# The order of VectorE's work in the expert turns of a two-layer hybrid decoder step

## The edit

On VectorE, each weight split of a turn is issued before the wait for the unit that it stood behind: the first split of a tile before the wait for the gate unit, the second before the wait for the up unit (and so before the product of gate and up, behind which it stood), and in the down units before the wait for the down unit. On ScalarE the split in the third down unit is issued before `turned` instead of after it, and on VectorE `turned` comes behind the third down split. No instruction is added or removed.

```diff
@@ ScalarE, turn
                 for m in range(KT):
+                    split_turn(it, 2 * GF + m)
                     if m == 2:
                         turned(it + 1)
-                    split_turn(it, 2 * GF + m)
@@ VectorE, turn
                 for f in range(GF):
                     af, sg = AFG[:, f % 2, :], SGG[:, f % 2, :]
+                    split_turn(it, 2 * f)
                     dve.wait_ge(sem["unit_done"], it * EU + (base + 2 * f + 1))
                     both(sg, f % 2, "sums_v")
-                    split_turn(it, 2 * f)
+                    split_turn(it, 2 * f + 1)
                     dve.wait_ge(sem["unit_done"], it * EU + (base + 2 * f + 2))
                     both(af, 2 + f % 2, "sums_v")
                     dve.wait_ge(sem["sums_v"], it * (2 * GF) + (2 * f + 2))
                     dve.wait_ge(sem["ssilu_a"], it * GF + (f + 1))
                     tt(af, af, sg, ALU.mult, "saf_v")
-                    split_turn(it, 2 * f + 1)
                     dve.wait_ge(sem["sahi_a"], it * GF + (f + 1))
                     tt(AG[:, f, 1, :], af, AG[:, f, 0, :].bitcast(F32), ALU.subtract, "sglu_v")
```

## The program it belongs to

```python
def _swiglu(h, wg, wu, wd):
    return (jax.nn.silu(h @ wg) * (h @ wu)) @ wd

def _moe(h, w_router, b_router, w_g, w_u, w_d):
    logits = (h @ w_router).astype(jnp.float32) + b_router.astype(jnp.float32)
    probs = jax.nn.softmax(logits, axis=-1)
    topv, topi = lax.top_k(probs, TOP_K)
    topv = topv / jnp.sum(topv, axis=-1, keepdims=True)
    gates = jnp.sum(jax.nn.one_hot(topi, N_EXPERTS, dtype=jnp.float32) * topv[..., None], axis=-2)
    y = jnp.zeros(h.shape, jnp.float32)
    for e in range(N_EXPERTS):
        y = y + gates[..., e:e + 1] * _swiglu(h, w_g[e], w_u[e], w_d[e]).astype(jnp.float32)
    return y.astype(h.dtype)
```

## Where the time went without the edit

| what | value |
|---|---|
| median of 3 runs | 2045.66 us (2043.82 to 2046.89) |
| profiled execution: its own time / span | 2048.75 us / 2047.1 us |
| TensorE matmuls busy | 1859.3 us (91%) |
| TensorE weight loads busy (overlaps the matmuls) | 1775.1 us (87%) |
| VectorE busy | 1181.6 us (58%) |
| ScalarE busy | 871.9 us (43%) |
| expert turns: low splits on VectorE | 240 instructions, 317.6 us |
| chain that ended last | TensorE 77%, VectorE 11%, ScalarE 5% |

### Its profile

The page is one execution under the profiler, slowest core; times in us unless marked ns, Lnnn a source line. Parts: engine busy times, 40 slices in busy tenths (PEclk is TensorE's granted clock), DMA queues, the critical chain, the costliest instruction groups (busy, mean ns, idle before and its releaser), DMA issues.

```text
span 2047.1 us, 35375 instructions
## 1 busy us (share of the span) xinstructions
PE 1859.3 (91%) x14277; PEld 1775.1 (87%) x14277; DVE 1181.6 (58%) x1755; ACT 871.9 (43%) x1304; POOL 186.1 (9%) x226
## 2 busy tenths in 40 slices
PE   4999998987999999979999989959999999999983
PEld 4989987787999999979988878849999999999973
DVE  4765444565333233356744347558788788788773
ACT  6532133544222222256222336336555556556542
POOL 2022200000200000010321001000000000000021
PEclk9999999898999999989999889979999999999995
DMA  4311021112952223222111211237778678678673
GB/s 151 91 46 34 30 74 56 37 56 73 385 217 91 81 93 112 77 65 85 40 34 33 73 56 46 68 106 243 236 249 271 216 249 274 214 250 271 215 217 84
DMA packets 74993, 271.20 MB, mean 132 GB/s; under 512 B 13728, under 2 KB 16176, under 8 KB 72832
## 3 DMA queue, kind: packets, MB, share of 16 engines
q1 hardware_dynamic: 63328, 219.77, 33.6%
q0 software_dynamic: 11552, 49.81, 7.3%
HBM read 234.22 MB, written 35.32 MB: 132 GB/s over the span
## 4 chain that ended last, share of the span: by engine, by line
PE 77%; DVE 11%; ACT 5%; issue 3%; DMA 2%; POOL 1%; SPq 0%; DVEq 0%; POOLq 0%; ACTq 0%
PE ps L647 75%; DVE sb_w_lo L2324 3%; DVE sb_s L1680 2%; ACT sb_s L1203 2%; DVE sb_afg L2360 1%; ACT sb_w_hi L1196 1%; DVE sb_s L1688 1%; DVE sb_w_lo L1677 1%; PE ps L1135 1%; DMA sb_w_raw<-in_wd 1%; ACT L1203 1%; DVE sb_h_lo L1680 0%; PE ps L1125 0%; DMA sb_rows<-rows_y,sb_token_slot 0%; DVE sb_x L1680 0%
## 5 line engine op out<-in xcount | busy, mean ns | idle before, releaser
L647 PE MATMUL ps<-sb_h_hi,sb_w_hi 128*128 128x260 f32 x1904 | 558.3, 293 | 31.6 <-DVE sb_h_lo L1680 20.8
L647 PE MATMUL ps<-sb_h_hi,sb_w_lo 128*128 128x260 f32 x1904 | 547.8, 288 | 0.0
L647 PE MATMUL ps<-sb_h_lo,sb_w_hi 128*128 128x260 f32 x1904 | 547.5, 288 | 0.0
L647 PEld LDWEIGHTS ps<-sb_h_hi,sb_w_hi 128*128 128x128 f32 x1904 | 370.0, 194 | 42.9 <-issue 24.8
L647 PE MATMUL ps<-sb_hg,sb_w_hi 128*128 128x320 f32 x1408 | 378.2, 353 | 15.2 <-DVE sb_w_lo L2324 8.4
L1614 ACT ACTIVATE sb_w_hi<-sb_w_raw 128x1024 fp32r<-128x1024 f32 (+1 forms) x241 | 276.1, 1146 | 251.6 <-PE ps L647 233.4
L1196 ACT ACTIVATE sb_w_hi<-sb_w_raw 128x1024 fp32r<-128x1024 f32 (+2 forms) x141 | 150.6, 1070 | 546.0 <-PE ps L647 545.9
L647 PEld LDWEIGHTS ps<-sb_h_lo,sb_w_hi 128*128 128x128 f32 x1904 | 369.9, 194 | 1.2 <-issue 1.0
L647 PEld LDWEIGHTS ps<-sb_h_hi,sb_w_lo 128*128 128x128 f32 x1904 | 369.4, 194 | 0.0
L1677 DVE TENSOR_TENSOR sb_w_lo<-sb_w_raw,sb_w_hi 128x1024 fp32r<-128x1024 f32 (+2 forms) x141 | 177.7, 1261 | 318.9 <-ACT sb_w_hi L1196 318.8
L647 PE MATMUL ps<-sb_hg,sb_w_lo 128*128 128x160 f32 x1408 | 331.6, 236 | 0.0
(11 more groups left out here) (282 smaller groups left out, 2432.6 us busy)
## 6 DMA issues: line engine op xcount, KB each, us to landing
sb_w_raw<-in_wgu SPq DMA_DIRECT2D x223, 512.0 KB, 4.2
sb_w_raw<-in_wd SPq DMA_DIRECT2D x80, 704.0 KB, 7.1
sb_w_raw<-in_wz SPq DMA_DIRECT2D x62, 512.0 KB, 3.5
rows_y<-sb_s POOLq DMA_DIRECT2D x16, 1280.0 KB, 33.3
sb_w_raw<-in_wo SPq DMA_DIRECT2D x16, 384.0 KB, 3.1
rows_y<-sb_x POOLq DMA_DIRECT2D x16, 320.0 KB, 5.6
sb_x<-in_xT SPq DMA_DIRECT2D x8, 260.0 KB, 5.7
rows_h<-sb_rows POOLq DMA_DIRECT2D x5, 416.0 KB, 5.1
```

The costliest lines, as they stand in the source:

```text
L647: return pe.matmul(out, lhsT, rhs, start=start, stop=stop, skip_group_check=True)
```

## Forecast, written ahead of the run

The prediction took TensorE to bound the expert turns, waiting mostly for VectorE's weight splits. It summed 2045.7 - 12 (shorter split stall) + 18 (new stall at the fifth down unit) = 2052 us, range 2036 to 2066.

## Timing with the edit

The edit cost 1.3% of the run time.

The changed kernel takes 2076.78 us (median of 4 runs, 2070.07 to 2079.62) against 2045.42 us before (4 runs, 2043.82 to 2046.89). The ratio on record is 1.0134, with a 95% interval of 1.0111 to 1.0157: 27 us slower. The profiled execution took 2070.07 us, the fastest of its four, with a span of 2068.4 us; before it was 2048.75 us with a span of 2047.1 us.

A forecast was written before the change was run, and what follows sets the result against it.

The forecast's parts named there:

- The gain of VectorE's new order: Expert turns: TensorE's stall for VectorE's weight splits falls only from 3.0 to about 1.5 us per turn, 12 us gained.
- VectorE's way from the product of gate and up to its remainder: VectorE's chain per tile: ScalarE's copy of the product now stands in it, so product to remainder takes about 0.75 us.
- its cycle for a tile: VectorE's splits, reductions and product chain: some 4.3 us against 4.14 for TensorE's two units, so VectorE falls slowly behind.
- The new pause: TensorE's fifth down unit waits for the third's bank to be reduced: about 2.3 us, 18 us in eight turns.
- The reduction of the third down unit: On VectorE, behind the conversion chain (4.6 us before), which starts one unit later: done 5.1 us after that unit's end.
- The way to the faster side: Splits' stall vanishes wholly (24 us), conversion's costs at most 16: about 2038 us; chance of faster by over 0.2%: 0.18.
- the splits' stall: TensorE's waits for VectorE's weight splits in the expert turns: 24.2 us in 65 waits, 3.0 us per turn.

## Review

### Why the prediction was right in direction and wrong in size

It forecast 2052 us, slower, with a range of 2036 to 2066; measured were 2076.78 us, by the ratio 27 us above the kernel before. The main cause of the outcome is ScalarE's new order in the third down unit: the high split, which must wait for that unit's end, stands ahead of the conversion of the next turn's tokens. With that order alone put back the kernel takes 2039.16 us and is faster than before (ratio 0.9953, 0.9935 to 0.9972); with that order alone in the kernel before it takes 2097.47 us (1.0219, 1.0179 to 1.0259).

- *The gain of VectorE's new order, forecast as 12 us.* Right in kind, a little high: 0.47%, some 9.6 us, by the run with ScalarE's order put back. VectorE's way from the product of gate and up to its remainder (the product less ScalarE's high copy) took 0.73 us (0.75 forecast), and its cycle for a tile 4.24 us (4.3 forecast; 4.46 in the kernel before), more than TensorE's 4.14 for the same tile. So VectorE does fall behind, and the weight loads' waits for low splits went from 24.2 us to 14, a saving of 1.3 us per turn and not 1.5. Left out of the sum was the other end of that lag: at the start of the down units TensorE waits 0.63 us in a turn for the remainder, which came later. A turn is thus 0.8 us shorter, about 6 us in eight; the last turn, which had a pause of its own before, gives some 2 us more.
- *The new pause, forecast as 2.3 us per turn, 18 us.* TensorE's fifth down unit writes the bank of the third and waits until VectorE has reduced that one. Right: 2.34 us in six turns of eight, for the cause that was named. The reduction of the third down unit came 4.61 us after that unit's end (4.6 forecast) because ScalarE's high split and conversions, and VectorE's eight behind them, started one unit later. With the pause filled by useless matmuls, so that only the lateness was left, the kernel took 2058.77 us against 2039.16 with ScalarE's order put back: 19.6 us for eight turns.
- *The step that failed: "a new stall of about 2.3 us, 18 us in eight turns" priced the pause by its length alone.* What comes behind it costs almost as much. TensorE's granted clock fell from 1.00 to 0.50, from 2.4 to 1.2 GHz, behind the pause in seven of eight turns, and the down matmuls took 0.55 us instead of 0.35 until it rose again. Such turns took 79.15 to 80.52 us; the one turn in which the clock held took 77.61, with the same pause of 2.34 us. When the pause was filled, every turn but the last kept the clock and took 77.6 to 77.7 us. By the ratios (1.0134 with the pause, 1.0053 with it filled) the clock's part is 0.8%, about 17 us. The size is less sure than the cause: the two profiled executions differ by 13 us (2070.07 and 2056.74), the medians, each against its own runs of the kernel before, by 21. The trace of the kernel before held the warning: the last turn's own pause of 2.29 us is followed there by some 3 us at a granted clock of 0.50.

From the kernel before, about 10 us are gained by VectorE's order, 20 lost in the pauses and 17 lost by the clock behind them. That this makes 27 is no check, as the three are differences along one row of kernels. The traces give a check: a turn goes from 75.84 us to 75.05 with VectorE's order alone, to 77.62 with ScalarE's order and the pause filled, and to 79.15 to 80.52 where the pause stands open and the clock falls. Without the clock the forecast would have been near: the kernel with its pause filled is by its ratio 11 us above the kernel before, against the 6 forecast. The way to the faster side that was named (the splits' stall gone, the conversion costing 16 us) did not come about: 14 us of that stall stayed, and the conversion's cost 20 us even without the clock.

### What to carry to other kernels

An instruction that waits for the unit now running must not stand ahead of one that could run beside it: on a queue that goes in order, moving a split one line up moved the whole conversion chain one unit later, though no engine got more work. Where several queues work on one chain, move a step on each and ask of each what its own wait is; here a like move was a gain on VectorE and a loss on ScalarE. A pause of a TensorE that was busy and at full clock had two prices here, its length and, in most turns, the clock behind it; the second can be tested by filling the pause with matmuls that nobody reads.

### What the hardware showed that was not expected

The same pause can cost the clock or leave it; what decides it is not shown. Behind seven pauses of about 2.3 to 3.1 us the clock stood at 0.50 for some 3 to 7 us, and behind one of 2.34 us it held 1.00; behind the pauses of 3.95 us in the kernel before with ScalarE's new order alone the 16 us of down units showed 0.79 in each of the seven turns ahead of the last. Pauses of up to 1.3 us in the gate and up units never cost it, nor did one of 1.58 us in the last turn with ScalarE's order put back. The one pause over 2 us between the units of the kernel before (2.29 us, in its last turn) did, with 0.50 from 1975 to 1978 us, and so did one of 2.10 us that the added matmuls left in the last turn of the filled kernel.

The Trainium skill, page "TensorE: Matmul & The Clock Gate", section "HAM oscillation — how this bites in real kernels", tells of a matmul kernel whose TensorE falls back to half rate in each wait between two bursts, so that every burst starts slowly. This trace agrees in part, with a wait for VectorE in the place of a transfer: 0.50 behind seven of the eight pauses, and 1.00 behind one. The waits there are longer, about 3 to 5 us against 2.3 to 3.1 here.
